# A four-layer decoder step on eight cores: squares added on VectorE before the ones-matmul, one pool of 13 small buffers, and the first block's loads put first

## The chip, the cores and the metric

The kernel runs on the 8 cores of one Trainium2 chip, each with its own share of the batch: one prompt sequence of 2048 tokens and 16 sample sequences of 8 tokens, 2176 columns in all. The cores don't exchange data. The metric is the device time of the slowest core in microseconds (us).

## The reference, cut to what matters

```python
def rmsnorm(x, g):  # in 32 bits
    return x * lax.rsqrt(jnp.mean(x * x, axis=-1, keepdims=True) + EPS) * g

def mixer_layer(h, p_i, ...):
    z = rmsnorm(h, g_mix) @ w_in
    xa, gate_b, gate_c, u, v, c_in = jnp.split(z, SPLITS, axis=-1)
    y_a = gate_b * causal_dwconv(gate_c * xa, hist_a, conv_a_w)
    v = layernorm(gelu(v), ln_b_g, ln_b_b)
    y_b = gelu(u) * (chunk_spatial_mix(v, w_s) + b_s)
    glu = c_in[..., :D_C] * sigmoid(c_in[..., D_C:])
    y_c = silu(layernorm(causal_dwconv(glu, hist_c, conv_c_w) + conv_c_b, ln_c_g, ln_c_b))
    mixed = concat([rmsnorm(y_a, g_out_a), rmsnorm(y_b, g_out_b), rmsnorm(y_c, g_out_c)])
    h = h + mixed @ w_out
    f = rmsnorm(h, g_ffn)
    h = h + (silu(f @ w_gate) * (f @ w_up)) @ w_down
    h = h + sigmoid(rmsnorm(h, g_ple) @ w_ple_gate) * (p_i @ w_ple_proj)
    return h, ...
# 4 such layers, then a last rmsnorm; model width 1024, inner width 2816
```

The new states of both convolutions and the last normalised rows of v are outputs too.

## The kernel before, in words

The residual H lies in SBUF in 32 bits for all 2176 columns, as 8 chunks of 128 channels on the partitions. The columns are cut into three parts (THIRDS) of two blocks each: 384 and 384, 384 and 384, 256 and 384. One layer of one part is a task, so there are 12. A task has a mixer (`mixer`, lines 510 to 841) and a feed-forward part with the embedding behind it (`ffn`, 848 to 923); the mixer of task k is laid beside the feed-forward part of task k − 1, so that TensorE can take work from either.

No order is written out by hand. Each step is added to a plan as a node with an engine, a modelled duration, a position in its stream and the buffers that it needs, and `Plan.order` (193 to 298) then walks through modelled time: an engine takes the next node whose inputs are there and whose buffers are free (`fits`), TensorE by position, ScalarE and VectorE by the time at which it became ready, GpSimd loads ahead of other work. The order found is fixed in the program; on the chip each engine runs its own list strictly and waits on semaphores. A buffer belongs to a node's values from the node that takes it to the last one that uses it. Pools of buffers: 8 PSUM banks, 7 of `tmp` (32 bits, 384 columns: evictions), 3 of `sq` (squares in bf16, two chunks each), 2 of `vg` (values of v on their way through the layer norm), 4 of weight slots `f` and 2 of `m`, and 4 for the factors of the norms (`rf`, `rm`).

A norm over H (`hnorm`, 489) works on one block: four squares on ScalarE of two chunks each, in bf16 (L465); eight matmuls with a 128 x 128 matrix of ones, which add up over the partitions and, in PSUM, over the chunks (L469); the factor by Ln and Exp on ScalarE (L478, L480); and eight scalings on VectorE into NRM in bf16 (L486). There are six such norms in each task, two ahead of the mixer, two ahead of the feed-forward part and two ahead of the embedding's gate, and two more at the end of each of the last three tasks: 78. The norms of the groups in Y use the same `sums` with 2 or 3 chunks. Sums of H are mostly spread out: as soon as two chunks have got their last addition (L837 after w_out, L882 after w_down, L910 after the embedding), their square can run.

Weights come from HBM in 32 bits through rings of slots, by DMAs that GpSimd issues (`Ring.take`, L402) and that turn them into bf16; MSLOT holds the mixer's, FSLOT the others'. SP issues the loads of H, small tables, shifted copies of GB for the long convolution (L581) and the outputs. In the first mixer the order of the work is C (two slots), V, U, A, then w_out. The embedding's unit takes a `tmp` buffer at its first matmul, which passes through ScalarE (L906), VectorE (L908) and GpSimd (L910).

At the start the loads of H for task 0 (L954, four chunks each), those of the rings and a copy of old states from HBM to HBM (L546, one for each layer) have nothing to wait for.

Of the kernel before, what the change touches and what calls it, by code (L numbers as in the profile page):

```python
# [7 lines left out]
F32 = mybir.dt.float32  # L8
# [9 lines left out]
BW = 384  # L18
# [8 lines left out]
PIECES = ((0, 8), (8, 8), (16, 6))  # L27
POOLS = {"ps": 8, "tmp": 7, "rf": 2, "rm": 2, "sq": 3, "vg": 2, "f": 4, "m": 2}
CLS_IN = 8.0
CLS_EV = -3.0  # L30
MIX_TILES = 198
FFN_TILES = 616
MSTART = 0.0
# [106 lines left out]
class Node:  # L140
    __slots__ = ("eng", "ops", "dur", "tab", "pos", "cls", "nbytes", "vals", "alloc", "nin", "out", "ready", "done", "seq", "chain")

class Plan:
# [8 lines left out]

    def add(self, eng, ops, dur, pos=0.0, tab=None, cls=0, nbytes=0, alloc=(), after=()):
        nd = Node()
        nd.eng, nd.ops, nd.dur, nd.tab, nd.pos, nd.cls, nd.nbytes = eng, ops, dur, tab, pos, cls, nbytes
        nd.nin = 0
# [36 lines left out]
    def order(self, S):  # L193
# [38 lines left out]
        def fits(nd):  # L232
            want = {}
            for v in nd.alloc:
                want[v.kind] = want.get(v.kind, 0) + 1
            return all(len(free[k]) >= n for k, n in want.items())

# [62 lines left out]
def build_program():  # L300
# [32 lines left out]
    with es:  # L333
# [12 lines left out]
        VN = sb("VN", [128, 6, 384], BF16)  # L346
        VG = sb("VG", [128, POOLS["vg"], 384], F32)
        BST = sb("BST", [128, POOLS["vg"], 8], F32)
        FSLOT = sb("FSLOT", [128, POOLS["f"], FSW], BF16)
        MSLOT = sb("MSLOT", [128, POOLS["m"], MSW], BF16)  # L350
        SQ = sb("SQ", [128, POOLS["sq"], 2, BW], BF16)
        RB = sb("RB", [128, POOLS["rf"] + POOLS["rm"], BW], F32)
        TMP = sb("TMP", [128, POOLS["tmp"], BW], F32)
        VEC = sb("VEC", [128, NV], F32)
        CW = sb("CW", [128, 64], F32)
# [68 lines left out]
        class Ring:  # L424
            def __init__(self, kind, tile, src, layout):
                self.kind, self.tile, self.src, self.layout = kind, tile, src, layout
                self.n, self.last = 0, None

            def take(self, tag, l):
# [80 lines left out]
        def mixer(task):  # L510
# [28 lines left out]
            if lastt:  # L539
                dma(NAB[:, :, 2:34], sa[l], 49000, writes=[("NAB", j) for j in range(3)])  # L540
                for j in range(2):
# [543 lines left out]
```

How the kernel before makes its waits and increments, by code:

```python
        def emit(e, name):  # L967
            for (wl, fn, semname, inc) in S.ops[name]:
                for (s, v) in wl:
                    e.wait_ge(SEM[s], v)
                ins = fn(e)
                if inc:
                    ins.then_inc(SEM[semname], inc)
# [17 lines left out]
        @block.sync  # L991
        def _(e):
            emit(e, "sp")
            for (s, v) in finals:
                if v:
                    e.wait_ge(SEM[s], v)
```

## Time and profile before

| what | value |
|---|---|
| median of 3 runs | 3904.36 us (3396.52, 3904.36, 4031.28) |
| the profiled execution | 3426.65 us |
| its span on the slowest core (core 5) | 3425.1 us |
| spans of the eight cores | 3380.4 to 3425.1 us |
| instructions on core 5 | 65863 |

The profile is one execution, and its rows are those of core 5. A row of the timeline has the start, the time from the first to the last end, engine, line, operation, what it writes and reads, and how many instructions it merges; in brackets the idle time ahead of it and who ended it. Matmuls overlap in time, so that a sum of their durations says less than the distance from one to the next. PEld is the load of weights on TensorE, SPq the queue of DMAs that SP issues.

### The profile page before, as it was taken

How to read it: one execution, taken by the hardware profiler on the slowest of the kernel's cores; microseconds unless marked ns; L12 is line 12 of the kernel's file. 1: busy time of each engine (PE TensorE's matmuls, PEld its weight loads, DVE VectorE, ACT ScalarE, POOL GpSimd, SP SyncE). 2: the span in 40 equal slices, each digit the busy share in tenths (PEclk: the TensorE clock that was granted, in tenths of full speed). 3: DMA queues.
4: the chain of work that ended last, by engine and by line, in shares of the span. 5: the costliest groups of instructions: out<-in, count | busy, mean ns of one | idle time of the engine just before them, and what ended most of it. 6: DMA issues, size and time to landing. Idle time of an engine off the chain costs nothing.

```text
span 3425.1 us, 65863 instructions; the slowest of 8 cores (3380.4 to 3425.1 us)
## 1 busy us (share of the span) xinstructions
PE 3336.4 (97%) x22856; PEld 2080.2 (61%) x22856; DVE 1665.1 (49%) x3321; ACT 1718.6 (50%) x2572; POOL 761.3 (22%) x1172
## 2 busy tenths in 40 slices
PE   4899999999999999999999999999999999999997
PEld 2455566666665556666666555666666555666675
DVE  2644554554553564454454456345446445535634
ACT  3554555357356355346555635535546544663513
POOL 1120132222122113123113112222212211221212
PEclk9899999999999999999999999999999999999999
DMA  7375566666666647666667555765766655666585
GB/s 178 59 154 97 88 130 110 98 120 114 109 105 116 99 82 141 108 100 126 106 106 126 96 94 90 140 109 92 134 107 102 122 96 97 128 127 106 100 140 108
DMA packets 149265, 381.96 MB, mean 112 GB/s; under 512 B 20816, under 2 KB 73168, under 8 KB 148944
## 3 DMA queue, kind: packets, MB, share of 16 engines
q0 software_dynamic: 92864, 330.28, 58.4%
q1 hardware_dynamic: 56080, 47.47, 4.7%
q8 instruction: 193, 3.16, 0.4%
q14 instruction: 128, 1.05, 0.1%
HBM read 673.71 MB, written 12.78 MB: 200 GB/s over the span
## 4 chain that ended last, share of the span: by engine, by line
PE 92%; DMA 2%; ACT 2%; DVE 1%; issue 1%; SPq 1%; DVEq 0%; ACTq 0%; POOL 0%; POOLq 0%
PE PS L410 86%; PE PS L469 4%; PE PS L594 2%; DMA H<-xin 1%; DMA Y<-GB 1%; DVE NRM L486 1%; SPq L581 1%; ACT L478 1%; PE PS L736 1%; ACT SQ L465 1%; DMA FSLOT<-w_ffn 1%; ACT RB L478 0%; SPq L398 0%; DVE H L486 0%; ACT RB L480 0%
## 5 line engine op out<-in xcount | busy, mean ns | idle before, releaser
L410 PE MATMUL PS<-NRM,FSLOT 128*128 128x384 bf16 (+1 forms) x9984 | 1659.1, 320 | 4.3 <-DVE H L882 2.3
L410 PEld LDWEIGHTS PS<-NRM,FSLOT 128*128 128x128 bf16 x9984 | 980.7, 99 | 579.7 <-issue 12.8
L410 PE MATMUL PS<-NRM,MSLOT 128*128 128x384 bf16 (+1 forms) x4608 | 804.9, 321 | 5.4 <-DVE NRM L486 4.9
L410 PE MATMUL PS<-ACTB,FSLOT 128*128 128x384 bf16 (+1 forms) x4608 | 779.9, 319 | 0.0
L410 PEld LDWEIGHTS PS<-NRM,MSLOT 128*128 128x128 bf16 x4608 | 453.8, 99 | 276.5 <-issue 20.4
L402 POOL DMA_DIRECT2D FSLOT<-w_ffn x468 | 255.0, 545 | 1632.2 <-PE PS L410 1365.3
L410 PEld LDWEIGHTS PS<-ACTB,FSLOT 128*128 128x128 bf16 x4608 | 448.1, 98 | 261.1 <-issue 5.5
L863 DVE TENSOR_TENSOR ACTB<-TMP,PS 128x384 bf16<-128x384 f32 (+1 forms) x528 | 275.6, 529 | 624.6 <-PE PS L410 576.3
L861 ACT ACTIVATE TMP<-PS 128x384 f32<-128x384 f32 (+1 forms) x528 | 241.8, 472 | 554.8 <-PE PS L410 535.6
L882 DVE TENSOR_TENSOR H<-H,PS 128x384 f32<-128x384 f32 (+1 forms) x576 | 305.5, 531 | 344.2 <-PE PS L410 334.0
L465 ACT ACTIVATE SQ<-H 128x768 bf16<-128x768 f32 (+1 forms) x312 | 244.9, 803 | 291.4 <-DVE H L882 125.7
L486 DVE SCALAR_TENSOR_TENSOR NRM<-H,VEC,RB 128x384 bf16<-128x384 f32 (+1 forms) x576 | 330.0, 640 | 77.6 <-ACT RB L480 77.4
L469 PE MATMUL PS<-SQ,ONES 128*128 128x384 bf16 (+1 forms) x912 | 213.8, 328 | 53.4 <-ACT SQ L465 37.0
L910 POOL TENSOR_TENSOR H<-TMP,H 128x384 f32<-128x384 f32 (+1 forms) x192 | 182.3, 967 | 197.4 <-DVE TMP L908 194.1
L861 ACT ACT_TABLE_LOAD x155 | 198.9, 1283 | 36.7 <-PE PS L410 34.7
L765 ACT ACTIVATE TMP<-PS 128x384 f32<-128x384 f32 (+1 forms) x72 | 33.8, 469 | 349.1 <-PE PS L410 307.4
L837 DVE TENSOR_TENSOR H<-H,PS 128x384 f32<-128x384 f32 (+1 forms) x192 | 100.0, 529 | 133.8 <-PE PS L410 133.0
L402 POOL DMA_DIRECT2D MSLOT<-w_mix x120 | 65.4, 545 | 434.1 <-PE PS L410 240.8
L469 PEld LDWEIGHTS PS<-SQ,ONES 128*128 128x128 bf16 x912 | 89.5, 100 | 118.6 <-issue 64.0
L478 ACT ACT_TABLE_LOAD x107 | 137.3, 1283 | 26.9 <-PE PS L469 25.5
L465 ACT ACTIVATE SQ<-Y 128x768 bf16<-128x768 f32 (+2 forms) x168 | 115.9, 715 | 66.9 <-PE PS L469 48.0
L486 DVE SCALAR_TENSOR_TENSOR NRM<-Y,VEC,RB 128x384 bf16<-128x384 f32 (+1 forms) x192 | 103.2, 594 | 73.4 <-ACT RB L480 72.1
(83 smaller groups left out, 1952.4 us busy)
## 6 DMA issues: line engine op xcount, KB each, us to landing
FSLOT<-w_ffn POOLq DMA_DIRECT2D x420, 512.0 KB, 6.5
MSLOT<-w_mix POOLq DMA_DIRECT2D x84, 768.0 KB, 8.8
MSLOT<-w_mix POOLq DMA_DIRECT2D x36, 512.0 KB, 5.6
FSLOT<-w_ffn POOLq DMA_DIRECT2D x48, 384.0 KB, 4.5
Y<-GB SPq DMA_DIRECT2D x128, 103.0 KB, 8.5
H<-xin SPq DMA_DIRECT2D x10, 768.0 KB, 16.5
y<-H SPq DMA_DIRECT2D x10, 768.0 KB, 16.0
Y<-GB SPq DMA_DIRECT2D x32, 144.0 KB, 7.9
```

What stands on the lines that cost most here:

```text
L402: return P.add("pool", [(lambda e: e.dma_start(out=out_f(), in_=in_), list(reads), list(writes), list(fence), sem, 16)], 0.6, pos=cur[0].p ...
L410: ops.append((lambda e, out_f=out_f, l_=l_, r_=r_, i=i, n=len(pairs): e.matmul(out_f(), l_(), r_(), start=(i == 0), stop=(i == n - 1)), li ...
L465: act(lambda e, sq=sq, c=g[0], w=w: e.activation(SQ[:, sq.i, 0:w, 0:n], src(c, w), AF.Copy if copy else AF.Square), n * w, [keys(c) for c ...
L469: ops.append((lambda e, sq=sq, k=k, a=(idx == 0), z=(idx == nch - 1): e.matmul(bank(bk, n), ONES[:], SQ[:, sq.i, k, 0:n], start=a, stop=z) ...
L478: P.add("act", [(lambda e: e.activation(rbt(rb, n), bank(bk, n), AF.Ln, bias=EPSC[:, 0:1], scale=inv_n), [("EPSC",)], [bk, rb], [], None, ...
L486: dve(lambda e, c=c: e.scalar_tensor_tensor(dst(c), src(c, 1), gcol(c), rbt(rb, n), ALU.mult, ALU.mult), n, [keys(c), rb, ("VEC",)], [dstk ...
L594: ops.append((lambda e, o=o, w=w, kind=kind, q=q, g=g, z=z: e.matmul(PS[32 * g:32 * g + 32, bk.i, o:o + w], WD[:, j * 32 + q * 4 + g, :], ...
L837: dve(lambda e, bk=bk, m=m, g0=g0, n=n: e.tensor_tensor(H[:, m, g0:g0 + n], H[:, m, g0:g0 + n], bank(bk, n), ALU.add), n, [], [bk, ("H", t ...
L861: act(lambda e, bg_=bg_, ti=ti, n=n: e.activation(TMP[:, ti.i, 0:n], bank(bg_, n), AF.Silu), n, [], [bg_, ti], tab="silu", cls=CLS_EV)
L863: dve(lambda e, bu=bu, ti=ti, jl=jl, b=b, n=n: e.tensor_tensor(ACTB[:, jl, b * BW:b * BW + n], TMP[:, ti.i, 0:n], bank(bu, n), ALU.mult), ...
L882: dve(lambda e, bk=bk, m=m: e.tensor_tensor(H[:, m, g0:g0 + n], H[:, m, g0:g0 + n], bank(bk, n), ALU.add), n, [], [bk, ("H", t, m, b)])
L910: pool(lambda e, ti=ti, m=m: e.tensor_tensor(H[:, m, g0:g0 + n], TMP[:, ti.i, 0:n], H[:, m, g0:g0 + n], ALU.add), n, [ti], [("H", t, m, b)])
```

## The change

Norms over H (8 chunks) make the same four squares, but VectorE adds them up in 32 bits: first squares 1 and 2 into two accumulators, one for each half of a pair, then square 3 onto these, and at last square 4, whose own place takes the result in bf16. TensorE then multiplies the two remaining halves with ones. The adds are nodes of two instructions each.

The pools `tmp`, `sq` and `vg` become one of 13 buffers of 384 x 4 bytes. A norm's first square takes three at once (itself and the two accumulators) and is placed only where 5 more are free (`SPARE`).

Loads of H for task 0 are cut in two, and the first loads of the rings read a key of H, so that they wait for it: the first of MSLOT for chunks 0 and 1 of block 0, the second for all of block 0, the first of FSLOT for all of block 1. The copy of the old states waits until GB of its task has been written. The two constants from which the streams' positions are worked out follow the count of matmuls.

```diff
-POOLS = {"ps": 8, "tmp": 7, "rf": 2, "rm": 2, "sq": 3, "vg": 2, "f": 4, "m": 2}
+POOLS = {"ps": 8, "tmp": 13, "rf": 2, "rm": 2, "f": 4, "m": 2}
-MIX_TILES = 198
-FFN_TILES = 616
+MIX_TILES = 186
+FFN_TILES = 610
+T2 = True
+SPARE = 5
...
-            return all(len(free[k]) >= n for k, n in want.items())
+            return all(len(free[k]) >= n + (nd.spare if k == "tmp" else 0) for k, n in want.items())
...
-        SQ = sb("SQ", [128, POOLS["sq"], 2, BW], BF16)
+        SQ = TMP[:].bitcast(BF16).rearrange("p t (k n) -> p t k n", k=2)
+        VG = TMP
...
+        MW.first = {0: [("H", 0, 1, 0)], 1: [("H", 0, 7, 0)]}
+        FW.first = {0: [("H", 0, 7, 1)]}
...
+            if len(chunks) == 8 and T2:
+                bk, sqs = Val("ps"), []
+                acc = [Val("tmp"), Val("tmp")]
+                for c0 in range(0, 8, 2):
+                    sq = Val("tmp")
+                    sqs.append(sq)
+                    act(lambda e, sq=sq, c0=c0: e.activation(SQ[:, sq.i, :, 0:n], src(chunks[c0], 2), AF.Square),
+                        2 * n, [keys(c) for c in chunks[c0:c0 + 2]], [sq], alloc=[sq] if c0 else [sq] + acc,
+                        after=list(after) + sqs[:1] if c0 else after, cls=cls, spare=0 if c0 else SPARE)
+                    if c0:
+                        P.add("dve", [(lambda e, sq=sq, c0=c0, k=k: e.tensor_tensor(
+                            (SQ[:, sq.i, k, 0:n] if c0 == 6 else TMP[:, acc[k].i, 0:n]),
+                            (SQ[:, sqs[0].i, k, 0:n] if c0 == 2 else TMP[:, acc[k].i, 0:n]), SQ[:, sq.i, k, 0:n], ALU.add),
+                            [sqs[0], sq] if c0 == 2 else [acc[k], sq] if c0 == 4 else [acc[k]], [sq] if c0 == 6 else [acc[k]], [], None, 1)
+                            for k in range(2)], 2 * (0.16 + 0.00105 * n), pos=cur[0].pos(), cls=cls)
+                last = sqs[3]
+                P.add("pe", [(lambda e, k=k: e.matmul(bank(bk, n), ONES[:], SQ[:, last.i, k, 0:n], start=(k == 0), stop=(k == 1)),
+                              [last, ("ONES",)], [bk], [], None, k) for k in range(2)],
+                      2 * n * COL, pos=cur[0].pos() - 0.02, alloc=[bk])
...
-                sq = Val("sq")
+                sq = Val("tmp")
...
-                dma(ncs_o[l, :, :, 0:352], sc[l, :, :, 128:480], 360000)
+                dma(ncs_o[l, :, :, 0:352], sc[l, :, :, 128:480], 360000, after=[("G", j, b) for j in range(2) for b in range(2)])
...
-                bk, vg = Val("ps"), Val("vg")
+                bk, vg = Val("ps"), Val("tmp")
...
-                    for k0 in range(0, 8, 4):
+                    w = 4 if k else 2
+                    for k0 in range(0, 8, w):
```

## Rows read from the trace of the kernel before

**Rows 1.** Cores: span and mean granted clock.
```profile
core 2: 3393.3 us, clock 0.993
...
core 5: 3425.1 us, clock 0.981
```
**Rows 2.** The page's engine totals: busy us, share of the span, instructions.
```profile
PE 3336.4 (97%) x22856; PEld 2080.2 (61%) x22856; DVE 1665.1 (49%) x3321; ACT 1718.6 (50%) x2572; POOL 761.3 (22%) x1172
```
**Rows 3.** Busy time by stage: stage, length, then each engine, clock, DMA.
```profile
0.00:38.00 38.00, 3.97 (x11) 0.83 (x12) 6.09 (x17) 7.11 (x9) 6.44 (x23) 1.00 0.93 193
38.00:100.00 62.00, 48.76 (x336) 24.81 (x335) 19.55 (x40) 37.63 (x61) 13.11 (x20) 0.84 0.61 142
100.00:150.00 50.00, 37.49 (x217) 20.59 (x216) 43.71 (x83) 24.52 (x42) 8.20 (x13) 0.81 0.33 62
1140.00:1425.00 285.00, 284.64 (x1928) 172.83 (x1927) 141.59 (x275) 139.84 (x209) 63.09 (x94) 0.98 0.62 108
3300.00:3425.00 125.00, 107.08 (x778) 75.51 (x776) 49.23 (x104) 37.46 (x68) 30.14 (x43) 0.95 0.63 112
```
**Rows 4.** Groups by line and shape: count, busy us, mean ns, idle before.
```profile
L410 PE MATMUL PS<-NRM,FSLOT 128*128 128x384 bf16 x8320 | 1476.5, 329 | 0.1
...
L465 ACT ACTIVATE SQ<-H 128x768 bf16<-128x768 f32 x260 | 213.3, 838 | 223.7 <-DVE H L882 106.2 <-DVE H L837 67.8 <-PE PS L469 29.7
...
L465 ACT ACTIVATE SQ<-H 128x512 bf16<-128x512 f32 x52 | 32.2, 629 | 67.6 <-PE PS L469 23.8 <-DVE H L837 21.4 <-DVE H L882 19.5
...
L721 DVE TENSOR_TENSOR Y<-Y,RB 128x384 f32<-128x384 f32 x40 | 20.5, 553 | 16.4 <-ACT RB L712 16.4
```
**Rows 5.** Timeline: a run of matmuls, and two subtracts back to back.
```profile
2120.53 5.36 PE L410 MATMUL PS<-NRM,FSLOT 128*128 128x384 bf16 x32
...
65.42 1.02 DVE L717 TENSOR_TENSOR Y<-Y,RB 128x384 f32<-128x384 f32 x2
```
**Rows 6.** Timeline: eight scalings without and with GpSimd's adds beside them.
```profile
29.74 4.33 DVE L486 SCALAR_TENSOR_TENSOR NRM<-H,VEC,RB 128x384 bf16<-128x384 f32 x8 [20.71 <-ACT RB L480]
...
983.30 2.26 POOL L910 TENSOR_TENSOR H<-TMP,H 128x384 f32<-128x384 f32 x2 [0.79 <-DVE TMP L908]
983.54 5.61 DVE L486 SCALAR_TENSOR_TENSOR NRM<-H,VEC,RB 128x384 bf16<-128x384 f32 x8
```
**Rows 7.** Timeline: VectorE's last run.
```profile
3412.87 7.49 DVE L486 SCALAR_TENSOR_TENSOR H<-H,VEC,RB 128x256 f32<-128x256 f32 x16 [2.23 <-ACT RB L480]
```
**Rows 8.** Waits of TensorE, 200 to 3200 us: total, times, longest.
```profile
PE PS L469 <- ACT SQ L465: 1.6, 5, 0.6
PE PS L410 <- DVE NRM L486: 0.6, 3, 0.2
```
**Rows 9.** Timeline of the start.
```profile
25.76 1.58 ACT L465 ACTIVATE SQ<-H 128x768 bf16<-128x768 f32 x2 [12.18 <-DMA H<-xin]
...
36.01 1.58 ACT L465 ACTIVATE SQ<-H 128x768 bf16<-128x768 f32 x2 [6.44 <-DMA H<-xin]
...
38.33 6.39 PE L410 MATMUL PS<-NRM,MSLOT 128*128 128x384 bf16 x32
...
42.95 1.58 ACT L465 ACTIVATE SQ<-H 128x768 bf16<-128x768 f32 x2
...
58.40 0.60 POOL L402 DMA_DIRECT2D MSLOT<-w_mix  x1 [15.39 <-PE PS L410]
...
68.26 4.15 PE L410 MATMUL PS<-MSLOT,NRM 128*128 128x384 bf16 x16 [3.09 <-DMA MSLOT<-w_mix]
```
**Rows 10.** The page's DMA queues: packets, MB, share of 16 engines.
```profile
q1 hardware_dynamic: 56080, 47.47, 4.7%
```
**Rows 11.** Timeline of the embedding: units, and GpSimd's adds.
```profile
953.50 1.04 PE L410 MATMUL PS<-NRM,FSLOT 128*128 128x256 bf16 x8
...
958.67 0.72 POOL L910 TENSOR_TENSOR H<-TMP,H 128x256 f32<-128x256 f32 x1 [1.75 <-DVE TMP L908]
...
989.77 4.00 POOL L910 TENSOR_TENSOR H<-TMP,H 128x384 f32<-128x384 f32 x5 [1.52 <-DVE TMP L908]
```

More of the change, by code:

```diff
@@ L140 @@
 class Node:
-    __slots__ = ("eng", "ops", "dur", "tab", "pos", "cls", "nbytes", "vals", "alloc", "nin", "out", "ready", "done", "seq", "chain")
+    __slots__ = ("eng", "ops", "dur", "tab", "pos", "cls", "nbytes", "vals", "alloc", "nin", "out", "ready", "done", "seq", "chain", "spare")
 class Plan:
@@ L151, in __init__, with add @@
         self.deps = []
-    def add(self, eng, ops, dur, pos=0.0, tab=None, cls=0, nbytes=0, alloc=(), after=()):
+    def add(self, eng, ops, dur, pos=0.0, tab=None, cls=0, nbytes=0, alloc=(), after=(), spare=0):
         nd = Node()
+        nd.spare = spare
         nd.eng, nd.ops, nd.dur, nd.tab, nd.pos, nd.cls, nd.nbytes = eng, ops, dur, tab, pos, cls, nbytes
@@ L346, in build_program @@
         VN = sb("VN", [128, 6, 384], BF16)
-        VG = sb("VG", [128, POOLS["vg"], 384], F32)
-        BST = sb("BST", [128, POOLS["vg"], 8], F32)
+        BST = sb("BST", [128, POOLS["tmp"], 8], F32)
         FSLOT = sb("FSLOT", [128, POOLS["f"], FSW], BF16)
         MSLOT = sb("MSLOT", [128, POOLS["m"], MSW], BF16)
-        SQ = sb("SQ", [128, POOLS["sq"], 2, BW], BF16)
         RB = sb("RB", [128, POOLS["rf"] + POOLS["rm"], BW], F32)
         TMP = sb("TMP", [128, POOLS["tmp"], BW], F32)
+        SQ = TMP[:].bitcast(BF16).rearrange("p t (k n) -> p t k n", k=2)
+        VG = TMP
         VEC = sb("VEC", [128, NV], F32)
@@ L382, in build_program, with one @@
         cur = [Stream(0.0, 1.0, 1.0)]
-        def one(eng, fn, dur, reads=(), writes=(), fence=(), alloc=(), tab=None, cls=0.0, after=()):
+        def one(eng, fn, dur, reads=(), writes=(), fence=(), alloc=(), tab=None, cls=0.0, after=(), spare=0):
             P.add(eng, [(fn, list(reads), list(writes), list(fence), None, 1)], dur, pos=cur[0].pos(), tab=tab, cls=cls,
-                  alloc=alloc, after=after)
+                  alloc=alloc, after=after, spare=spare)
         def act(fn, n, reads=(), writes=(), tab=None, **k):
@@ L427, in __init__ @@
                 self.n, self.last = 0, None
+                self.first = {}
             def take(self, tag, l):
@@ L439, in take @@
                 tile = self.tile
-                i = pdma(lambda: tile[:, v.i, 0:nk * w], src, size * 4, v, writes=[v], alloc=[v])
+                i = pdma(lambda: tile[:, v.i, 0:nk * w], src, size * 4, v, writes=[v], alloc=[v],
+                         reads=self.first.get(self.n - 1, ()))
                 if self.last is not None:
@@ L457, in sums @@
         def sums(chunks, n, src, keys, after=(), copy=False, cls=0.0):
+            if len(chunks) == 8 and T2:
[17 more added lines that the diff above has]
+                      2 * n * COL, pos=cur[0].pos() - 0.02, alloc=[bk])
+                cur[0].w += 2 * n * COL
+                return bk
             bk = Val("ps")
@@ L952, in build_program @@
                 for b, (g0, n, _) in enumerate(THIRDS[k]):
-                    for k0 in range(0, 8, 4):
-                        dma(H[:, k0:k0 + 4, g0:g0 + n], xin[:, k0:k0 + 4, g0:g0 + n], 2048 * n,
-                            writes=[("H", k, k0 + c, b) for c in range(4)], after=[("G", 0, 1)] if k else [])
+                    w = 4 if k else 2
+                    for k0 in range(0, 8, w):
+                        dma(H[:, k0:k0 + w, g0:g0 + n], xin[:, k0:k0 + w, g0:g0 + n], 512 * w * n,
+                            writes=[("H", k, k0 + c, b) for c in range(w)], after=[("G", 0, 1)] if k else [])
             if k < NTASK:
```

## The prediction

> **What bounds the kernel now.** I read the clock and span of the cores first, then the page's line of engine totals, then busy time by stage, then the groups of instructions, and last the rows around single places. The page shows core 5, whose granted clock is lower than the others' (0.981; core 2 has 0.993) and which needs 3425.1 us where core 2 needs 3393.3 [rows 1]. TensorE is busy 97% of the span, VectorE 49% and ScalarE 50% [rows 2]. The table by stage says where the other 3% lie: between 0 and 150 us TensorE stands 34.0, 13.2 and 12.5 us in the three stages, 60 in all, and in a middle stretch, 1140 to 1425, it stands 0.36 of 285 [rows 3]. At the end it stands 125 − 107.1 = 17.9. So in the middle every TensorE instruction that goes is time gained, as long as nothing later takes its place; at the start a transfer or a chain of dependent steps decides.
>
> **The sums on TensorE.** A norm over H makes four squares of two chunks (L465: 260 + 52 = 312 of them, so 65 norms of 384 columns and 13 of 256 [rows 4]) and now 8 matmuls with ONES. The change leaves 2 of the 8. A matmul costs its place in the queue, not its own length of 329 ns [rows 4]: 32 of 384 columns take 5.36 us [rows 5], so one takes (5.36 − 0.33)/31 = 0.162, and one of 256 columns two thirds of that, 0.108. Removed: 65 × 6 × 0.162 + 13 × 6 × 0.108 = 63.2 + 8.4 = **72 us**, all on the engine that sets the end. The sums of Y (2 and 3 chunks) stay.
>
> **The adds on VectorE.** Each norm gets 6 adds, SBUF to SBUF, 468 in all. The nearest row is the 32-bit multiply of Y and RB (L721), 553 ns for 384 columns [rows 4]. That is at most 468 × 0.553 = 259 us, so VectorE goes from 1665 to 1924 us, 56%: in total its free half covers it. On a norm's chain only the last pair counts, since the earlier adds run while later squares are made: two back to back take 1.02, as the two subtracts L717 [rows 5], and with a hand-over some 1.3 us, less what the six matmuls no longer hold up. Nothing excludes that this nets to zero; the upper end is the same work beside GpSimd: eight L486, which also read two SBUF inputs, take 4.33 us alone and 5.61 when two L910 of GpSimd fall into them [rows 6], 1.3 times as long. The Trainium skill, SBUF — State Buffer, "SBUF: two separate sides", speaks against the change here: a VectorE instruction with two SBUF inputs and a GpSimd instruction that reads SBUF lock each other out, each for a whole instruction. By that rule alone an add could wait out a whole L910, and a norm's tail would grow by about 1 us more; the rows agree in direction, with (5.61 − 4.33)/8 = 0.16 us for each instruction. I take the rows' price.
>
> **Where the adds are not free.** From 100 to 150 us VectorE is busy 43.7 of 50 us [rows 3] while TensorE waits. The two norms of the second mixer task fall just ahead of this stage and into it: 12 adds, 12 × 0.553 = 6.6 us, with 0 and 8 as bounds. I take **+5**. At the end VectorE scales the last two blocks in one run of 16, 7.49 us [rows 7]; the last block's square is made while this runs, so its adds stand in VectorE's order behind the eight scalings of the block ahead (half of 7.49), and only then come 2 matmuls, L478 and L480, which now hide under those scalings. The second eight start some 3.5 us later; with 1.5 us for the other exposed norms of the last task **+5** (2 to 8).
>
> **The middle.** Four norms of a task (two over the sums after w_out, two ahead of the embedding's gate) fall where two tasks meet, and their chains grow by 1.3 us. What covers them now is the other task's work: between 200 and 3200 us TensorE waits 1.6 us in all for squares and 0.6 for NRM [rows 8]. A new wait of 0 to 4 us at each of 11 junctions is possible; nearest is the 0.36 us of the middle stretch [rows 3], so I take 0.5 each, **+6** (0 to 44).
>
> **One pool of 13, with the gate.** 7 + 3 + 2 buffers become 13. A norm now holds up to 6 (two accumulators and its squares), and its first square is not placed until 8 are free. That can put a norm later in ScalarE's written order, and with it its adds on VectorE, its two matmuls, and whatever waits for NRM; I cost it inside the 0 to 44 above. For the V units it is a gain: they had two buffers and can now run ahead, but it can show only where TensorE waits, in the first mixer; 0 to 5 us, taken as nothing.
>
> **The start.** Now the loads of H from SP and those of both weight rings from GpSimd are all issued in the first 6 us and share the DMA engines: they are 0.93 busy up to 38 us, and TensorE does 11 matmuls [rows 3]. The second half of block 0 is squared at 25.76, block 1 from 36.01, the first projection runs at 38.33; the load of V's weights is issued at 58.40, when the C weights are used up, and its first matmul starts at 68.26 [rows 9]. After the change H comes in 8 loads of two chunks; the first MSLOT waits for the first of them, the second for all of block 0, FSLOT for all of block 1, and the copies of the old state for each task's GB. Behind GpSimd's waits stand only loads and small preparations that nothing needs ahead of the first norm; on SP's queue the small tables come after H as before. How fast H arrives when it is ahead of the rest is not in the trace. Its queue moved 47.47 MB in 4.7% of the span of 16 engines [rows 10], 161 us, so 295 KB/us: block 0 (1.57 MB) takes at least 5.3 us and block 1 as much again. With MP's load and the first MSLOT beside it I estimate block 0 at about 12 us and block 1 at about 19, against 25.8 and 36.0: 14 to 17 us earlier. Block 1's second squares, which stand behind evictions until 42.95 [rows 9], can win up to 7 us more, and V's load, 9.9 us from issue to use, some 6 where it meets less traffic: 30 at most. From the other side, the order makes 38 us of DMA work no less, and V's load may now meet FSLOT's four: 12 at least. I take **−22**. The first mixer moves by this as a whole, since what follows hangs on V's weights.
>
> **The sum.** −72 − 22 + 5 + 5 + 6 = **−78 us**; bounds −72 − 30 + 0 + 2 + 0 = −100 and −72 − 12 + 8 + 8 + 44 = −24. The profiled execution took 3426.65 us (span 3425.1 and 1.55 around it): 3349. The three runs shown lie at 3396.52, 3904.36 (the median) and 4031.28; the profile is near the lowest and 12% below the median, and the forecast is for that level. Without core 5's lower clock, as core 2 and the run of 3396.52 have it, the sum gives 3318. I put the forecast at **3325**, nearer to that run. The bounds from both starts are 3296 and 3403. Two per cent, about what a measurement of this kernel can tell from no change, is 68 us: the forecast is just beyond.
>
> **Rivals.** (1) The saving is partly handed back at the junctions: the longer chains and the gate make a wait of 3 to 4 us at each of 11, 33 to 44 in place of 6, so −78 becomes −51 to −40, about 3350. For it: four norms and the embedding's evictions meet there. Against: 2.2 us of such waits in 3000 now [rows 8]. (2) The gate decides, and it is slower. The embedding holds a buffer from the first matmul of its unit, 953.50, until GpSimd's add at 958.67 has ended, 5.9 us; five L910 stand in one run of 4.00 us [rows 11]. With such a backlog fewer than 8 of 13 are free for 6 us or so. Then a norm's four squares, which now trickle out as H is finished, start together at the end: 3 × 0.84 more [rows 4], and the pair of adds, 6 + 2.5 + 1.3 = 9.8 us a chain. With two such chains in a row at 12 tasks, 24 × 9.8 = 235, less 94 won: slower by 141, near 3540. It decides from 94/24 = 3.9 us exposed per chain. Against it: much of such a delay falls on the task that is not due yet. (3) The loads at the start come no earlier, because the DMA engines are 0.93 busy whatever the order [rows 3]: −56 in place of −78, 3341 to 3347. (4) The start gives 30 and the freer V units 5: −90 to −100, near 3300.
>
> **How the numbers follow.** Forecast 0.5, partly handed back 0.22, gate 0.1, start without gain 0.08, more at the start 0.1. Faster by over 2%: most of the forecast's half (0.4), the last case (0.1) and a little of the others, 0.53. Slower: the gate, 0.1. The rest, 0.37, is within 2%. The range, 3290 to 3400, takes in all but the gate and some of the tails.
>
> **What would show it.** Right: 156 matmuls of H's squares in place of 624; VectorE near 1910 us; the first projection before 22 us; TensorE's idle time in 285 us of the middle still under 2 us. Wrong: waits of TensorE for L465's squares or the new adds of more than 30 us between 200 and 3200 us, ScalarE idle ahead of a norm's first square, or V's weights later than 56 us.

## The result and the profile after

The changed kernel took 3371.5 us where the kernel before took 3397 to 3399: the ratio of the times is 0.992 (0.991 to 0.994, a 95% interval, as in all brackets behind ratios below). It is faster by 0.8%, inside the 2% that count as no change, where 2.1% was forecast. The profiled execution took 3370.0 us. Executions in which a die ran at a lower clock are left out of all times and ratios here, which is why they lie below the median of 3904 shown ahead.

The page's line of engine totals, against [rows 2], and the cores:

```profile
PE 3238.8 (96%) x22388; PEld 2026.6 (60%) x22388; DVE 1922.0 (57%) x3789; ACT 1645.5 (49%) x2518; POOL 789.3 (23%) x1172
```
```profile
core 0: 3364.3 us, clock 0.987
...
core 2: 3368.6 us, clock 0.987
```

TensorE has 468 instructions fewer, as planned, but its busy share fell from 97 to 96%, and core 2's granted clock from 0.993 [rows 1] to 0.987. VectorE got 468 more, and 1922 us of work. Busy time by stage, against [rows 3]:

```profile
0.00:38.00 38.00, 10.89 (x38) 4.29 (x39) 18.38 (x38) 14.35 (x17) 7.53 (x25) 1.00 0.60 142
38.00:100.00 62.00, 51.71 (x406) 28.53 (x404) 34.13 (x67) 36.19 (x62) 17.51 (x24) 0.94 0.63 141
100.00:150.00 50.00, 36.34 (x206) 20.65 (x205) 41.66 (x82) 29.05 (x43) 2.85 (x6) 0.86 0.32 55
1140.00:1425.00 285.00, 280.31 (x1927) 171.16 (x1925) 166.11 (x321) 137.22 (x207) 66.19 (x97) 0.99 0.61 109
3243.00:3368.60 125.60, 100.92 (x712) 69.91 (x710) 62.16 (x125) 36.38 (x65) 30.15 (x42) 0.91 0.57 105
```

In the first 38 us TensorE is busy 10.9 us in place of 4.0. In the stretch of the middle it stands 4.7 us where it stood 0.4, and at the end 24.7 where it stood 17.9. What it waits for between 200 and 3200 us, on core 0 (the kernel before waited 10.1 us there, none of it for Y<-GB):

```profile
PE PS L622 <- DMA Y<-GB: 26.2, 4, 11.5
PE PS L482 <- DVE TMP L476: 14.2, 5, 3.5
PE PS L413 <- DVE TMP L936: 4.2, 8, 0.9
PE PS L413 <- DMA FSLOT<-w_ffn: 2.6, 3, 1.2
```

So there are two new waits. L482 are the two matmuls with ONES, which wait for the new adds (L476): 3.4 to 3.5 us once in each layer, at 455, 1271, 2086 and 2902. L622 is the convolution, which waits for the shifted copies of GB, and the sum has no term for that: 11.55 us at 205 (six of the eight cores have this one) and 4.7 to 5.1 at 776, 1590 and 2406.

To put places to the loss, core 0 of each kernel is cut at the first and the last SILU of FFN (first and last start of that line in the view of one source line); the rest runs to the core's span. One core is a small sample, above all at the start, where the cores of one execution differ by up to 18 us. So the last two columns have the first stage as the mean of all eight cores, with its range, and the middle as the mean of cores 0 to 3.

| kernel | to first SILU | first to last | last to end | first stage, 8 cores | middle, cores 0 to 3 |
|---|---|---|---|---|---|
| before | 181.5 | 3150.8 | 60.6 | 176.6 (171.9 to 181.5) | 3151.8 |
| after | 162.2 | 3135.3 | 66.8 | 160.8 (156.2 to 163.7) | 3133.7 |
| b2: H's third part later | 161.8 | 3124.4 | 65.8 | 163.7 (157.9 to 171.1) | 3121.3 |
| b4: embedding's add on VectorE | 159.0 | 3112.0 | 65.3 | 160.8 (159.0 to 163.1) | 3114.1 |
| c1: b2 and b4 | 162.7 | 3096.7 | 64.4 | 162.0 (156.2 to 164.6) | 3098.9 |
| c2: c1, no gate | 171.9 | 3098.3 | 64.0 | 166.1 (160.8 to 171.9) | 3093.4 |
| c3: c1, ends on TensorE | 159.6 | 3097.9 | 58.9 | 162.2 (159.2 to 165.2) | 3099.7 |
| c4: c3, gate at 2 | 176.0 | 3083.4 | 60.8 | 171.1 (166.1 to 176.0) | 3078.7 |
| d2: c1, gate at 2, end on TensorE | 162.5 | 3075.2 | 59.1 | 171.6 (162.5 to 180.7) | 3078.9 |
| a1: start alone | 171.2 | 3158.7 | 59.7 | 173.4 (169.7 to 176.1) | 3158.6 |
| a2: start and pool, no adds | 160.3 | 3149.9 | 60.4 | 166.1 (160.3 to 173.9) | 3150.6 |
| a4: V units apart | 163.4 | 3131.7 | 66.2 | 167.7 (162.2 to 172.3) | 3132.9 |
| d1: adds and pool, old start | 179.4 | 3120.4 | 66.5 | 179.9 (175.5 to 181.9) | 3121.3 |

Of the 78 norms, 6 lie ahead of the first SILU and 4 behind the last, so of the 72 us of matmuls 62.5 went from the middle (57 × 0.972 + 11 × 0.648). The middle won 15.5 on core 0, and 18.1 in the mean of cores 0 to 3. The question of the study is where the other 47 of core 0 went.

### The profile page after: what moved, and what is told of

Same layout as the page of the kernel before. It is cut to its first block, busy times and chain, and to the rows that moved or that the text cites. A ratio compares the mean times of both kernels' runs of the same rounds, so it can differ in the third digit from the quotient of the medians.

```text
span 3368.6 us, 65137 instructions; the slowest of 8 cores (3354.7 to 3368.6 us)
## 1 busy us (share of the span) xinstructions
PE 3238.8 (96%) x22388; PEld 2026.6 (60%) x22388; DVE 1922.0 (57%) x3789; ACT 1645.5 (49%) x2518; POOL 789.3 (23%) x1172
## 4 chain that ended last, share of the span: by engine, by line
PE 89%; DMA 4%; DVE 3%; SPq 2%; issue 1%; ACT 1%; POOL 0%; DVEq 0%; ACTq 0%; POOLq 0%
PE PS L413 84%; DMA Y<-GB 2%; PE PS L622 2%; PE PS L497 1%; DVE NRM L514 1%; SPq L609 1%; SPq L401 1%; PE PS L482 1%; DMA MSLOT<-w_mix 1%; DMA FSLOT<-w_ffn 1%; DVE TMP L476 1%; PE PS L764 1%; DMA BSP<-bsP 0%; DVE TMP L936 0%; DMA H<-xin 0%
## 5 line engine op out<-in xcount | busy, mean ns | idle before, releaser
L413 PE MATMUL PS<-NRM,FSLOT 128*128 128x384 bf16 (+1 forms) x9984 | 1633.9, 318 | 10.4 <-DVE TMP L936 4.0
L413 PE MATMUL PS<-NRM,MSLOT 128*128 128x384 bf16 (+1 forms) x4608 | 782.5, 319 | 12.1 <-DVE NRM L514 11.1
L413 PE MATMUL PS<-ACTB,FSLOT 128*128 128x384 bf16 (+1 forms) x4608 | 766.9, 317 | 1.2 <-DMA FSLOT<-w_ffn 0.5
L889 ACT ACTIVATE TMP<-PS 128x384 f32<-128x384 f32 (+1 forms) x528 | 244.5, 472 | 595.7 <-PE PS L413 512.2
L910 DVE TENSOR_TENSOR H<-H,PS 128x384 f32<-128x384 f32 (+1 forms) x576 | 303.1, 530 | 300.8 <-PE PS L413 297.1
L472 ACT ACTIVATE TMP<-H 128x768 bf16<-128x768 f32 (+1 forms) x312 | 245.4, 804 | 229.0 <-DVE H L910 114.3
L476 DVE TENSOR_TENSOR TMP<-TMP 128x384 f32<-128x384 bf16 (+5 forms) x468 | 286.3, 644 | 29.0 <-ACT TMP L472 20.1
L493 ACT ACTIVATE TMP<-Y 128x768 bf16<-128x768 f32 (+2 forms) x168 | 117.6, 716 | 273.8 <-DVE Y L814 204.1
L938 POOL TENSOR_TENSOR H<-TMP,H 128x384 f32<-128x384 f32 (+1 forms) x192 | 209.4, 1108 | 177.1 <-DVE TMP L936 154.4
L934 ACT ACTIVATE TMP<-PS 128x384 f32<-128x384 f32 (+1 forms) x192 | 85.4, 472 | 83.0 <-PE PS L413 75.7
L622 PE MATMUL PS<-Y,WD 128*32 128x384 bf16 (+2 forms) x1792 | 72.9, 310 | 32.8 <-DMA Y<-GB 32.8
## 6 DMA issues: line engine op xcount, KB each, us to landing
Y<-GB SPq DMA_DIRECT2D x128, 103.0 KB, 10.9
```

What stands on the lines that cost most here:

```text
L413: ops.append((lambda e, out_f=out_f, l_=l_, r_=r_, i=i, n=len(pairs): e.matmul(out_f(), l_(), r_(), start=(i == 0), stop=(i == n - 1)), li ...
L472: act(lambda e, sq=sq, c0=c0: e.activation(SQ[:, sq.i, :, 0:n], src(chunks[c0], 2), AF.Square), 2 * n, [keys(c) for c in chunks[c0:c0 + 2] ...
L476: P.add("dve", [(lambda e, sq=sq, c0=c0, k=k: e.tensor_tensor((SQ[:, sq.i, k, 0:n] if c0 == 6 else TMP[:, acc[k].i, 0:n]), (SQ[:, sqs[0].i ...
L493: act(lambda e, sq=sq, c=g[0], w=w: e.activation(SQ[:, sq.i, 0:w, 0:n], src(c, w), AF.Copy if copy else AF.Square), n * w, [keys(c) for c ...
L622: ops.append((lambda e, o=o, w=w, kind=kind, q=q, g=g, z=z: e.matmul(PS[32 * g:32 * g + 32, bk.i, o:o + w], WD[:, j * 32 + q * 4 + g, :], ...
L889: act(lambda e, bg_=bg_, ti=ti, n=n: e.activation(TMP[:, ti.i, 0:n], bank(bg_, n), AF.Silu), n, [], [bg_, ti], tab="silu", cls=CLS_EV)
```

## The experiments

**Parts alone.** a1_start_only is the kernel before with the diff's edits of the loads.

> The kernel before with the start alone: H's first block in 8 loads of two chunks, the first weight loads behind them, the copy of the old state later. Theory 'start wins, and then part of it is given back where H's third part is loaded': first projection before 27 us, V's first matmul near 55 us, then a new wait of TensorE for the shifted copies of GB of 8 to 12 us at 190 to 210 us, so -8 to -14 us against before. Theory 'the give-back belongs to the one pool and the earlier V units': no such wait, and -18 to -24 us. Both: the waits between 210 and 3200 us stay below 5 us.

Ratio 0.9991 (0.9954 to 1.0028). Both theories fell: the start gives next to nothing alone, and not because of a wait near 200. The first stage is 10 us shorter on core 0 and 3 in the mean of eight, not 19, and the middle is 8 us longer. Two waits of core 0 show what the first stage ran into: the convolution for its copies, and V's matmuls for the GELU that fills V's buffers (VG).

```profile
51.34 2.75 PE L598 MATMUL PS<-Y,WD 128*32 128x384 bf16 x32 [12.25 <-DMA Y<-GB]
...
85.72 2.72 PE L410 MATMUL PS<-MSLOT,NRM 128*128 128x384 bf16 x8 [4.76 <-ACT VG L669]
```

a2_no_adds keeps the pool and the start:

```
-MIX_TILES = 186    +MIX_TILES = 198
-FFN_TILES = 610    +FFN_TILES = 616
-T2 = True          +T2 = False
```


> The changed kernel without the adds: 8 matmuls with ONES for a norm over H again, one pool of 13 and the new start kept; the gate is not used. Theory 'the waits for the shifted copies come from the pool (V units no longer held to two buffers)': waits of TensorE for Y<-GB stay at 25 to 35 us, the others go; 72 us of matmuls come back, so 3400 to 3410, slower than before by 5 to 10 us. Theory 'they come from the adds and the gate': such waits below 8 us, and 3375 to 3382.

Ratio 0.998 (0.9935 to 1.0025); of its seven runs four lie at 3380.8 to 3385.4 and three near 3407, so its time is not told apart from that of the kernel before. On core 0 the new waits of the middle are down to one of 8.6 us for the copies. So the repeated waits for copies came with the adds and the gate. The first stage is 160.3 here and 171.2 in a1 (166.1 and 173.4 in the mean of eight): in their own stage the new loads need the one pool to pay.

a3_spare0 turns the gate off, a4_v_two holds V units apart:

```
-SPARE = 5          +SPARE = 0                      (a3)
-... alloc=[bk, vg])
+... alloc=[bk, vg], after=[("VN", i - 2)] if i > 1 else ())   (a4)
```


> The changed kernel with the gate off (a norm's first square is placed as soon as its 3 buffers are free). Theory 'the gate makes mixer norms late and so bunches the C and V units': waits for Y<-GB fall below 10 us of 33 and the time to 3335 to 3350. Theory 'the gate is harmless, V's freed buffers and the price of the adds decide': 3360 to 3380, with 20 us or more of Y<-GB waits left.

> The changed kernel with the V units held two apart in the written order, as two buffers did before (unit i is placed after unit i-2 is through). Theory 'freed V units run in one clump and bring the convolution ahead of its shifted copies': waits for Y<-GB fall from 33 to below 10 us, the time to 3340 to 3352. Theory 'the clump is due to something else (late norms, DMA traffic)': Y<-GB waits of 25 us or more, 3365 to 3380. Both: TensorE's waits for the adds (42 us on core 2) stay within 10 us of that.

a3: 0.9968 (0.995 to 0.9986), slower than the changed kernel. Waits for the copies fell to 7.4 us, as the first theory said, but those for the adds rose from 14.2 to 32.4, so neither time was right. a4: 0.9932 (0.991 to 0.9955), with 24.0 us of waits for copies: the freed V units are not the cause of these. Its first stage is 7 us longer in the mean of eight.

**Four single suspects.** In b1_adds_at_3 the plan counts the pair of adds at three times its length; in b3_shifts_at_3 it counts the copies' bytes three times. b2_h3_later and b4_emb_on_dve change the work:

```
-  ... after=[("G", 0, 1)] if k else [])
+  ... after=[("G", 0, 1), ("VN", 5)][:k])              (b2)
-  for k in range(2)], 2 * (0.16 + 0.00105 * n), pos=...
+  for k in range(2)], 3.0 * 2 * (0.16 + 0.00105 * n), pos=...   (b1)
-  P.add("sp", ops, 2.9, pos=cur[0].pos(), nbytes=128 * wid * 16)
+  P.add("sp", ops, 2.9, pos=cur[0].pos(), nbytes=128 * wid * 16 * 3)   (b3)
-  pool(lambda e, ti=ti, m=m: e.tensor_tensor(H[:, m, g0:g0 + n], TMP..., H..., ALU.add),
+  dve(lambda e, ti=ti, m=m: e.tensor_tensor(H[:, m, g0:g0 + n], TMP..., H..., ALU.add),   (b4)
```


> The changed kernel, but the plan that writes the order counts a pair of adds at three times its 1.13 us (0.86 for 256 columns). Theory 'TensorE's written order puts a norm's two matmuls where the plan believes the adds done, and the adds are late there': waits for the adds between 200 and 3200 us fall from 14 to below 5 us (core 0), and the time by 5 to 12 us against the changed kernel, 3359 to 3366. Theory 'these norms are due, the chain itself is late': the same waits come back under another name (NRM, the weights), and the time stays within 4 us of 3371.

> The changed kernel, but the plan counts the bytes of the shifted copies three times. Theory 'the convolution is written ahead of copies that land later than the plan believes': waits for Y<-GB fall from 26 us (core 0, 200 to 3200) to below 8, and the time by 12 to 20 us, to 3351 to 3359. Theory 'there is no other work to put ahead of it': the waits stay above 18 us or another wait takes their place, 3365 to 3380.

b1: 1.034 (1.032 to 1.0361), far outside both. Waits for the adds fell to 7.4 us in the middle, but waits for NRM (26.3), the copies (28.3) and FSLOT (21.4) took their place. b3: 1.0086 (1.0066 to 1.0105), also outside both: on cores 4 to 7 no wait for the copies is left, but those for the adds (22.4 us on core 4) and new ones for ScalarE's Y stand in their place. Pricing a wait in the plan brought no time back; both kernels are slower than the one before.

> The changed kernel, with the load of H's third part held back in SP's order until the second mixer task's last V unit is through. Theory 'the load of H ahead of the shifted copies makes the wait of 11.6 us at 205': that wait falls below 3 us and the time by 8 to 12 us, to 3359 to 3363. Theory 'the DMA engines are full there whatever the order': the wait stays above 7 us or appears at the weights, and the time within 4 us of 3371.

Ratio 0.9884 (0.986 to 0.9907), 3355 to 3358 us: the first theory, somewhat larger. In the changed kernel, core 0, SP's queue issues the four loads of H's third part ahead of the last eight copies, and takes 28.34 us over it:

```profile
158.08 28.34 SPq L401 DMA_DIRECT2D H<-xin  x4
...
186.61 14.63 SPq L609 DMA_DIRECT2D Y<-GB  x8
...
205.43 2.75 PE L622 MATMUL PS<-Y,WD 128*32 128x384 bf16 x32 [11.55 <-DMA Y<-GB]
```

In b2 all 16 copies are issued first, the loads follow, and the convolution of 64 matmuls doesn't wait:

```profile
151.18 24.63 SPq L609 DMA_DIRECT2D Y<-GB  x16
...
176.64 13.30 SPq L401 DMA_DIRECT2D H<-xin  x4
...
185.31 2.78 PE L622 MATMUL PS<-Y,WD 128*32 128x384 bf16 x64
```

> The changed kernel with the embedding's last add (192 of them) on VectorE in place of GpSimd. Theory 'the new adds are stretched by GpSimd's adds beside them': their mean falls from 644 ns to 560 to 590, and the scalings' (665 for 384 columns) to 560 to 600. Theory 'they are stretched by other traffic': 630 or more. VectorE gets about 100 us more work, GpSimd some 190 less. If the stretched adds cost the junctions their time, TensorE's waits for the adds fall by a third and the time to 3355 to 3368; if VectorE's queue is what is late, the time rises to 3375 to 3395.

Ratio 0.9852 (0.9829 to 0.9876), 3344.5 and 3347.8 us. The adds take 533 ns on average and no longer 644. The groups by shape, of the changed kernel first (against [rows 4], where such an operation took 553), then of b4:

```profile
L938 POOL TENSOR_TENSOR H<-TMP,H 128x384 f32<-128x384 f32 x160 | 184.8, 1172 | 129.1 <-DVE TMP L936 115.1 <-ACT TMP L472 11.9 <-ACT TMP L934 1.3
L476 DVE TENSOR_TENSOR TMP<-TMP 128x384 bf16<-128x384 f32 x130 | 96.2, 740 | 8.2 <-ACT TMP L472 1.2
...
L476 DVE TENSOR_TENSOR TMP<-TMP 128x256 f32<-128x256 bf16 x26 | 21.9, 882 | 2.5 <-ACT TMP L472 2.5
```
```profile
L938 DVE TENSOR_TENSOR H<-TMP,H 128x384 f32<-128x384 f32 x160 | 84.0, 551 | 1.3 <-DVE TMP L936 0.5
L476 DVE TENSOR_TENSOR TMP<-TMP 128x384 bf16<-128x384 f32 x130 | 72.1, 556 | 8.3 <-ACT TMP L472 1.1 <-DVE TMP L476 0.5
...
L476 DVE TENSOR_TENSOR TMP<-TMP 128x256 f32<-128x256 bf16 x26 | 9.8, 419 | 1.7 <-ACT TMP L472 1.7
```

The means hide where it falls. The timeline of the changed kernel (core 2) where two tasks meet shows the last square of one norm, its six adds beside GpSimd's adds, and TensorE standing at the end of them:

```profile
440.12 5.63 DVE L514 SCALAR_TENSOR_TENSOR NRM<-H,VEC,RB 128x384 bf16<-128x384 f32 x8
...
443.76 0.62 ACT L472 ACTIVATE TMP<-H 128x512 bf16<-128x512 f32 x1
...
448.45 3.36 DVE L476 TENSOR_TENSOR TMP<-TMP 128x256 f32<-128x256 bf16 x2
...
448.86 1.00 POOL L938 TENSOR_TENSOR H<-TMP,H 128x384 f32<-128x384 f32 x1
...
450.39 4.55 POOL L938 TENSOR_TENSOR H<-TMP,H 128x384 f32<-128x384 f32 x4
...
452.20 1.89 DVE L476 TENSOR_TENSOR TMP<-TMP 128x256 f32<-128x256 f32 x2
...
454.48 1.27 DVE L476 TENSOR_TENSOR TMP<-TMP 128x256 bf16<-128x256 f32 x2
...
455.90 0.58 PE L482 MATMUL PS<-TMP,ONES 128*128 128x256 bf16 x2 [3.40 <-DVE TMP L476]
```

All six come after the last square, since VectorE is at the eight scalings of the block ahead. They take 3.36 + 1.89 + 1.27 = 6.5 us. In b4 (core 1) the same six stand in one run:

```profile
453.81 2.29 DVE L476 TENSOR_TENSOR TMP<-TMP 128x256 f32<-128x256 bf16 x6
...
458.26 0.38 PE L482 MATMUL PS<-TMP,ONES 128*128 128x256 bf16 x2
```

The norm's matmuls run 2.2 us behind the last add there, and TensorE doesn't wait: in the order written for b4, other matmuls fill the time up to them. So what cost time was a chain that came later than the plan had believed.

Between 200 and 3200 us of b4, core 0 no longer waits for the adds at all, while the waits for copies are not smaller (32.0 us). VectorE, with 192 instructions and 96.1 us more, is busy only 16 us longer (1938.4): the adds give back 52 us (286.3 to 234.0) and the scalings of H 29 (330.0 to 301.2).

**Together.** c1_emb_and_h3 is b2 and b4 in one; c2 turns its gate off; c3 sums on TensorE again at both ends; c4 is c3 with SPARE = 2.

```
+  ends = (task == 0 and goff == 0) or (task == NTASK - 1 and (goff == 16 or final))
-  bk = sums(list(range(8)), n, src, keys, after, cls=cls)
+  bk = sums(list(range(8)), n, src, keys, after, cls=cls, t2=not ends)       (c3, c4)
```


> The changed kernel with the embedding's last add on VectorE and the load of H's third part held back, together. Theory 'two separate losses' (0.70% by the one and 0.38% by the other, each alone against the changed kernel): 3329 to 3335. Theory 'the same wait was removed twice': 3341 to 3346, with a wait of TensorE of 8 us or more for the shifted copies near 205.

> As c1_emb_and_h3, with the gate off as well. Theory 'the gate bunches the C units and their copies, and its use was only to hide the stretched adds': waits for Y<-GB between 200 and 3200 fall from 18 us to below 8, waits for the adds there stay below 15, and the time is 5 to 15 us below c1_emb_and_h3. Theory 'without the gate norms are started that can't end, whatever an add costs': waits for the adds above 25 us, and the time 3 to 15 us above c1_emb_and_h3.

> As c1_emb_and_h3, with 8 matmuls with ONES again in the two first norms and in the last four (embedding's and final norms of the last task): 36 matmuls more, about 5 us. Theory 'at both ends the chain of a norm decides, and the adds stand in VectorE's order behind the scalings of the block ahead': the end (from the last SILU of FFN to the last matmul) takes 8 to 12 us less, the start 1 to 2 less, the time 5 to 12 us below c1_emb_and_h3. Theory 'the chain at the end is as long by the matmuls': within 3 us of c1_emb_and_h3.

> As c3_with_ends_on_pe, with the gate at 2 in place of 5 (a norm starts with 5 buffers free). If the gate's cost and use both grow evenly with it, waits for Y<-GB and for the adds lie between those of c1_emb_and_h3 and c2_with_no_gate, and the time within 5 us of c3_with_ends_on_pe.

c1: 0.9816 (0.9797 to 0.9835), 3330.9 to 3336.9 us: two separate losses. c2: 0.982 (0.9796 to 0.9843). Waits for copies fell from 18.5 to 2.5 and those for the adds are 8.1, as the first theory said, but the time didn't move: the middle is some 5 us shorter than c1's (cores 0 to 3), the first stage 4 us longer (eight cores). c3: 0.9802 (0.9779 to 0.9826): the end is 5.5 us shorter, less than the 8 I expected; the time is lower by some 3, which the intervals of c1 and c3 do not tell apart. c4: 0.9803 (0.9769 to 0.9837): its waits for copies are 1.4 us and its middle is 13 us shorter than c1's (20 in the mean of cores 0 to 3), but its first stage is 9 us longer in the mean of eight.

**The start once more, and the gate.** d1_old_start undoes the diff's edits of the loads; d4_start_and_h3 is a1 with b2's edit; d2_gate_at_2_and_end is c1 with SPARE = 2 and the last task's four norms on TensorE.

> The changed kernel with the old order of the first loads: adds and one pool kept. Theory 'the start gains some 16 to 20 us in its own stage and 11 are given back by the load of H's third part': the stage up to FFN's first SILU is 12 to 20 us longer, no wait of 11 us for the shifted copies near 205, and the time 3376 to 3384. Theory 'the start is worth nothing on balance, as in a1_start_only': within 3 us of 3371. Theory 'it is worth its 22': 3388 or more.

> The kernel before with the new start, and the load of H's third part held back as in b2_h3_later. Theory 'in a1_start_only the load of H took back what the start won': the wait of 12 us for the shifted copies goes, and the time falls from 0.999 of before to 0.995 or 0.996 (3380 to 3386). Theory 'without the one pool the start's gain is lost at the V units, which have two buffers': 0.998 to 1.000, with waits for VG left.

> As c1_emb_and_h3, with the gate at 2 and the last four norms on 8 matmuls (the first norms with adds). Theory 'the middle of c4_ends_and_gate_at_2 and the end of c3_with_ends_on_pe add up, and the longer start of c4 came from its first norms': waits for Y<-GB between 200 and 3200 below 5 us, the end some 5 us shorter than in c1, the start as in c1, so 3308 to 3320. Theory 'the gate at 2 makes the start longer by itself': the start 10 us or more longer than in c1, and 3322 to 3332.

d1 took 3374.3 and 3374.8 us (two runs, no interval): the start is worth 3 us on balance. By the table it wins 17 us in its stage and loses 15 in the middle, of which b2 gives 11 back; over more cores it wins 19 and loses 12. d4: 0.9998 (0.9986 to 1.001): without the one pool the start stays worth nothing, even with that load out of the way. d2: 0.9779 (0.9743 to 0.9815): **faster than both kernels**, by the ratios 2.2% below the one before, with an interval that reaches to both sides of 2%, and 1.4% below the changed one. Five of its six runs lie at 3316.5 to 3319.1 us, as the first theory had it, and one at 3339.5. Its middle is 21.5 us shorter than c1's (20.0 by cores 0 to 3), and only the gate differs there. Its start is "as in c1" on core 0 alone: in the mean of eight it is 9.6 us longer, and as long as c4's, which is the second theory's sign. The squares of one norm (c1, then d2, core 0) show how the gate acts:

```profile
711.88 0.83 ACT L472 ACTIVATE TMP<-H 128x768 bf16<-128x768 f32 x1
712.87 2.30 ACT L472 ACTIVATE TMP<-H 128x768 bf16<-128x768 f32 x3
...
734.66 4.32 DVE L514 SCALAR_TENSOR_TENSOR NRM<-H,VEC,RB 128x384 bf16<-128x384 f32 x8 [0.51 <-ACT RB L508]
...
763.37 2.75 PE L622 MATMUL PS<-Y,WD 128*32 128x384 bf16 x32 [6.43 <-DMA Y<-GB]
```
```profile
697.59 0.83 ACT L472 ACTIVATE TMP<-H 128x768 bf16<-128x768 f32 x1
...
700.86 0.85 ACT L472 ACTIVATE TMP<-H 128x768 bf16<-128x768 f32 x1
...
722.21 4.32 DVE L514 SCALAR_TENSOR_TENSOR NRM<-H,VEC,RB 128x384 bf16<-128x384 f32 x8
...
753.34 1.48 PE L623 MATMUL PS<-Y,WD 128*32 128x384 bf16 x32
```

With 5 spare buffers asked for, no square is placed until 711.88, and then four come in a row; with 2 they trickle from 697.59. The second block's norm is scaled 12 us later, the last copy is issued at 751.5 in place of 738.7, and the second half of the convolution waits 6.4 us at 763.37; in d2 it runs at 753.34 and doesn't wait. In the changed kernel such a wait stands in three layers.

## Why the prediction was wrong

**The removed matmuls: right.** 156 in place of 624, and the 468 were worth at least what they were counted at: in d2, where TensorE hardly waits, the middle is 75.6 us shorter than before on core 0, and 62.5 was the count.

**The step that failed is the middle, +6 us.** It measured +47 on core 0 (62.5 removed, 15.5 won) and +44 by cores 0 to 3: the size of rival (1), but only in part by its mechanism. Core 0's middle in the kernel before, the changed one and d2:

```profile
181.50:3332.30 3150.80, 3140.14 (x21840) 1976.11 (x21839) 1550.76 (x3090) 1602.86 (x2398) 714.29 (x1090) 1.00 0.63 113
...
162.20:3297.50 3135.30, 3086.79 (x21408) 1940.33 (x21409) 1773.71 (x3497) 1527.44 (x2338) 739.35 (x1089) 0.99 0.65 114
...
162.50:3237.70 3075.20, 3069.04 (x21407) 1935.41 (x21406) 1783.42 (x3673) 1542.55 (x2350) 542.18 (x913) 1.00 0.66 116
```

TensorE stands 48.5 us in place of 10.7, 38 more. By the waits this is 11.5 from the load of H's third part, some 15 from the copies that the gate delays and 14 from the adds, less 2 by which others shrank. The clock is the other part. At each of these eight waits core 0's granted clock fell to 0.5, the lower of its two levels (1.2 GHz); the kernel before never fell to it in core 0's middle. One of the eight stretches, and the sum of all:

```profile
775.80:779.20 3.40, 3.40 (x36) 1.81 (x37) 0.00 (x0) 0.60 (x2) 0.00 (x0) 0.50 0.04 12
...
sum 40.80, PE 29.30 PEld 15.12 DVE 1.16 ACT 12.52 POOL 3.89; mean PE 3.66 PEld 1.89 DVE 0.15 ACT 1.56 POOL 0.49
```

TensorE worked for 29.3 us of them at half speed, which costs 14.7. Together that is 5.5 us more than 47; the cut holds 432 matmuls fewer where the norms account for 408, and the other 24 are 3.9 of it. So the waits and the clock behind them are the whole loss, to within 2 us. The forecast's sum had no term for the clock.

Three judgements led there. First, I let only the last pair of adds count on a norm's chain, took the chain at 1.3 us longer and covered it with 0.5, because the kernel before waited only 2.2 us for squares and NRM [rows 8]. But where two tasks meet all six adds come after the last square, beside GpSimd's adds: 6.5 us against 2.3 in b4, whose middle is 23 us shorter. Second, I costed the gate inside a bound of that same wait, while it shows as a wait of the convolution for its copies, two steps behind the norm. Rival (2) had the squares "start together at the end", as c1 shows; it was wrong that the norm itself would be late (the convolution waits some 5 us in each of three layers, in place of 9.8 for each of 24 chains). Third, I followed SP's queue only up to the first tables. H's third part stood between the two groups of eight copies before, too:

```profile
186.62 3.11 SPq L398 DMA_DIRECT2D H<-xin  x4
```

There its loads were issued in 3.11 us, and GB of the second group was not written until 210.7. In the changed kernel they are triggered at 158.08, right behind four loads of FSLOT, with the DMA engines full from 160 to 200 us (a busy share of 1.01 to 1.07), and take 28.34; GB of the second group is written at 165.8, and its copies stand behind them. With the old start, in d1, they take 5.41.

**The price of the adds.** The 553 ns were right for an add alone (551 to 560 in b4). That the bound for VectorE, 1924 us, met the 1922.0 measured is luck: the adds were busy for 286.3 us, 27 over the 259 put for them, and VectorE's other work for 29 less than before, which no run explains. I took 0.16 us for each instruction beside GpSimd from [rows 6]; the mean over all 468 is (644 − 533) = 0.11, so as a mean it was fair. In the chain it was not: for the first pair (3.36 − 2 × 0.38)/2 = 1.3 us each. The Trainium skill, SBUF — State Buffer, "SBUF: two separate sides", has the two engines block each other for a whole instruction, and the trace agrees with it here: beside L938's 1.0 us an add is longer by about one such instruction, L938 itself takes 1172 ns on average where the same line, L910 before, took 1016, and with the adds on one engine the stretch is gone. The 1 us more for a norm's tail that I worked out by that rule was nearer than the rows' price I took; the tail itself, the last pair, grew by 0.5, and the six adds together by 4.2.

**The end, +5: too small.** The last stage grew by 6.2 us although 3.2 us of matmuls left it, so its chains cost 9.4. The mechanism is as forecast: the last pair of adds stands behind eight scalings. On core 0:

```profile
3345.86 0.46 PE L482 MATMUL PS<-TMP,ONES 128*128 128x256 bf16 x2 [3.86 <-DVE TMP L476]
...
3348.80 3.26 DVE L514 SCALAR_TENSOR_TENSOR H<-H,VEC,RB 128x256 f32<-128x256 f32 x8 [2.72 <-ACT RB L508]
3351.97 1.22 DVE L476 TENSOR_TENSOR TMP<-TMP 128x384 bf16<-128x384 f32 x2
3353.44 0.80 PE L482 MATMUL PS<-TMP,ONES 128*128 128x384 bf16 x2 [7.11 <-DVE TMP L476]
```

The wait above it, 3.86 us for adds beside GpSimd's, I had put at 1.5 for all other norms of the task. c3's last stage is 5.5 us shorter than c1's with the 3.2 us of matmuls back in it.

**The start, −22: right in its stage, and given back.** The stage lost 19.3 us on core 0 and 15.9 in the mean of eight. From d1 to the changed kernel only the loads differ, and there it loses 17.2 and 19.2, so the term was sound. The other term of this stage, +5 for adds where VectorE is full, came out at 4 on core 0 and 9 in the mean: d1, with adds and the old loads, is 2.1 us shorter and 3.4 longer than the kernel before, though six norms' matmuls, 5.8 us, left the stage. The first norm is summed at 15.75, the first projection is at 25.09 and not below 22, V's first matmul at 52.90, before the 56 I had set. Against [rows 9], on core 2:

```profile
15.75 0.80 PE L482 MATMUL PS<-TMP,ONES 128*128 128x384 bf16 x2 [15.75 <-DVE TMP L476]
...
25.09 1.01 PE L413 MATMUL PS<-NRM,MSLOT 128*128 128x384 bf16 x2 [8.54 <-DVE NRM L514]
...
52.90 5.49 PE L413 MATMUL PS<-MSLOT,NRM 128*128 128x384 bf16 x24 [1.90 <-DMA MSLOT<-w_mix]
```

That the freed V buffers were "taken as nothing" was probably wrong: a1 and a2, which differ by the pool, are 7 us apart in this stage in the mean of eight (11 on core 0), and a4, which holds the V units apart, is 7 us longer than the changed kernel.

**What stays open.** With the same first loads, the first stage is 162.0 us in the mean of eight cores with the gate at 5 (c1), 166.1 with none (c2) and 171 with the gate at 2 (c4 and d2), one execution each. By these, the gate at 2 that frees the middle makes the start longer. The written order differs; no run shows which step of it decides. And a1's middle is 7 us longer than before in the mean of cores 0 to 3; d4, with H's third part out of the way, has 3157.7 there, so it isn't that load.

## What to carry to other kernels

Moving work off the bounding engine wins its length only where the chain that takes its place is still covered, and that is to be asked at the places where the work runs, not of a mean over the kernel: look what GpSimd does in the microseconds in which a new VectorE operation with two SBUF inputs will stand. When a stage becomes faster, list every transfer that its progress triggers, since one of them may now meet other loads and hold up what the next stage needs. A guard on buffers delays what it guards, and the bill can come two steps behind, at an engine and a line that the change doesn't touch. And read a short stage on all cores: on core 0 alone, d2's start looked as short as c1's.

## What the hardware showed that I had not expected

Giving VectorE 96 us more work lengthened its busy time by 16 us, because GpSimd's 209 us of adds that disturbed it were gone; TensorE gained 23 us in the middle by it. And a wait costs more than its length. On core 2, behind the 3.40 us at 455.90, the granted clock was 0.62 for 3.6 us, a mean of its two levels, against 1.00 ahead of it and after; over core 0's middle such stretches cost 14.7 us on top of 38 of standing:

```profile
435.00:445.00 10.00, 9.23 (x57) 5.29 (x56) 10.00 (x17) 8.46 (x15) 2.98 (x4) 1.00 0.40 75
...
455.90:459.50 3.60, 3.60 (x15) 1.92 (x16) 0.50 (x1) 2.83 (x4) 0.06 (x1) 0.62 0.24 48
459.50:466.00 6.50, 6.50 (x45) 4.12 (x43) 5.58 (x14) 3.69 (x6) 1.04 (x2) 1.00 0.56 88
```
